# Gate projection of a hybrid decoder layer: four output-gate tiles in the input projection, output-projection products one at a time

## The edit

All 21 tiles go through the loop of `in_stage`; the last four are the gate tiles, and ScalarE's copy out of PSUM applies Silu to them. The steps at the end of that loop (the decay products, the square of the latents, the decay exponentials) keep their tile numbers, so that four tiles now come behind them. In the mixer the loads of the gate weights, the gain multiplications, the gate products, `take_z` and the Silu of unit 8 are gone. `delta_out` runs in units 4 to 7, the split of its rows (`delta_part` on ScalarE, `delta_rest` on GpSimd) in units 5 to 8, and the products of the first two output tiles with these rows come one chunk of the contraction (three products) to a unit, in units 7 to 14. Two smaller parts go with it: in the triangular inverse the masks of the first level are made for three heads before the last head's preparation, and TensorE waits for each head's preparation by itself; and in the norm behind the output projection the last square is made by ScalarE and summed by a TensorE product of its own. The diff leaves out lines that only declare semaphores.

```diff
@@ -53,7 +53,7 @@
 ROW_OF = tuple(range(QKV_T)) + (KI0, CQ0, CQ0 + 1, CKV0, CKV0 + 1) + tuple(range(Z0, Z0 + H))
-NIN = NPROJ - H
+NIN = NPROJ
 NEG = -1e30
@@ -237,7 +237,7 @@
                 act.wait_ge(summed, i + 1)
-                f(dest(i), bank(i)[:], ACT.Copy).then_inc(stored, 1)
+                f(dest(i), bank(i)[:], ACT.Silu if i > KI_AT + 4 else ACT.Copy).then_inc(stored, 1)
@@ -300,22 +300,25 @@
                 store(i - 2)
-                convolved(i - 6)
+                if i - 6 < QKV_T - 1:
+                    convolved(i - 6)
                 if i == 15:
...
                     log_of_gate()
-                if i >= 10 and i % 2 == 0:
+                if i in (10, 12, 14, 16):
                     roots((i - 10) // 2)
...
                     gate_exps()
-            act.wait_ge(stored, KI_AT + 3)
-            for c in range(2):
-                f(lsq[c], latent[c], ACT.Square).then_inc(lsq_s, 1)
+                if i == 16:
+                    act.wait_ge(stored, KI_AT + 3)
+                    for c in range(2):
+                        f(lsq[c], latent[c], ACT.Square).then_inc(lsq_s, 1)
+                if i == 18:
+                    decay()
             store(NIN - 2)
-            decay()
             store(NIN - 1)
@@ -432,9 +435,8 @@
                     convolve(i - 4)
-            gate_columns()
-            for j in range(NIN - 11, 2 * H):
-                normalise(j)
+                if i == 17:
+                    gate_columns()
             dve.wait_ge(decays, 1)
@@ -458,17 +460,17 @@
                     mm(t.bank[4][:], t.c(C_CENTRE), keys_i, start=True, stop=True).then_inc(mean, 1)
-                elif i == NIN - 1 and k == 1:
+                elif i == KI_AT + 4 and k == 1:
                     pe.wait_ge(g_s, 1)
...
                     mm(t.bank[5][:, 48:64], t.c(C_HALF0 + 1), early.g, start=True, stop=True).then_inc(cums, 1)
-                elif i == NIN - 1 and k == 2:
+                elif i == KI_AT + 4 and k == 2:
                     pe.wait_ge(csq_s, 1)
...
                     mm(t.bank[7][:], t.c(C_SAME), csq, start=True, stop=True).then_inc(lsum, 1)
-                elif i == NIN - 1 and k == 3:
+                elif i == KI_AT + 4 and k == 3:
                     for c in range(2):
@@ -585,6 +587,7 @@
             f(self.x_hi[:, c, :], self.x[:, c, :], ACT.Copy, scale=self.gain(c)).then_inc(self.x_high, 1)
+        f(self.y[:, DC - 1, :], self.x[:, DC - 1, :], ACT.Square).then_inc(self.last_squared, 1)
         self.split(act, self.OUT + 2)
@@ -664,7 +667,7 @@
         tt = self.t.nc.gpsimd.tensor_tensor
-        for c in range(DC):
+        for c in range(DC - 1):
             pool.wait_ge(self.out_stored, c + 1)
@@ -726,9 +729,11 @@
             if i == self.OUT:
-                pe.wait_ge(self.acc, DC - 1)
-                self.t.nc.tensor.matmul(self.t.bank[6][:], self.t.c(C_ONES), self.y[:, 0, :],
-                                        start=True, stop=True).then_inc(self.added, 1)
+                mm, ones = self.t.nc.tensor.matmul, self.t.c(C_ONES)
+                pe.wait_ge(self.last_squared, 1)
+                mm(self.t.bank[6][:], ones, self.y[:, DC - 1, :], start=True, stop=False)
+                pe.wait_ge(self.acc, DC - 2)
+                mm(self.t.bank[6][:], ones, self.y[:, 0, :], start=False, stop=True).then_inc(self.added, 1)
@@ -772,6 +777,7 @@
                   ((2, 12, 14), (2, 14, 16)), ((3, 0, 2), (3, 2, 4)), ((3, 4, 6), (3, 6, 8)), ((3, 8, 11), (3, 11, 13)))
+    DELTA_PART_AT = (5, 6, 7, 8)
     UNIT_BEST = {u: (3, 13 + u, 14 + u) for u in range(3)}
@@ -810,7 +816,6 @@
         lsq, log_inv = [row(2), row(3)], [row(i) for i in (8, 9, 10)]
-        zw = [ap[:, k:k + 2, :].rearrange("p c t -> p (c t)") for ap in (mix, front) for k in (0, 2)]
         zrow = [proj[:, Z0 + h, PAD:PAD + T] for h in range(H)]
@@ -846,8 +851,6 @@
                 sp.dma_start(buckets, a_in["buckets"]).then_inc(s["rel"], 16)
-                for h in range(2):
-                    sp.dma_start(zw[h], a_in["w_in"][NIN + h]).then_inc(s["z_in"], 16)
                 sp.wait_ge(s["strip_s"], 2)
@@ -862,10 +865,6 @@
                 sp.wait_ge(s["bias"], 16 * (P // COPIES))
-                sp.wait_ge(s["out"], NCH)
-                sp.wait_ge(s["z_in"], 32)
-                for h in range(2, H):
-                    sp.dma_start(zw[h], a_in["w_in"][NIN + h]).then_inc(s["z_in"], 16)
                 sp.wait_ge(s["up_out"], NUP)
@@ -891,14 +890,6 @@
-                def gain(h):
-                    w = zw[h].rearrange("p (c m) -> p c m", c=DC)
-                    nc.gpsimd.tensor_tensor(w, w, v[:, V_LN1:V_LN1 + DC].unsqueeze(2).to_broadcast([P, DC, P]),
-                                            ALU.mult).then_inc(s["z_gained"], 1)
-
-                pool.wait_ge(s["z_in"], 32)
-                gain(0)
-                gain(1)
                 for b in range(1, NB):
@@ -916,9 +907,6 @@
                 sum_bias(1)
-                pool.wait_ge(s["z_in"], 16 * H)
-                gain(2)
-                gain(3)
                 sum_bias(2)
@@ -929,8 +917,8 @@
                         tail.first_rest(pool, 1)
-                    if 10 <= u < 10 + H:
-                        tail.delta_rest(pool, u - 10)
+                    if u in DELTA_PART_AT:
+                        tail.delta_rest(pool, DELTA_PART_AT.index(u))
                 tail.gpsimd(pool)
@@ -1003,17 +991,18 @@
                         take_strip()
-                first_level(H - 1)
-                dve.wait_ge(s["prep"], H)
-
                 def level_mask(level, h):
...
-                for h in range(H):
+                for h in range(H - 1):
+                    dve.wait_ge(s["at"], h + 1)
                     level_mask(1, h)
+                first_level(H - 1)
+                level_mask(1, H - 1)
+                dve.wait_ge(s["prep"], H)
                 for level in range(1, LEVELS):
@@ -1075,13 +1064,10 @@
                     dve.wait_ge(s["oinv"], h + 1)
-                    dve.wait_ge(s["z_silu"], h + 1)
-                    link(stt(qeg[:, h, :], qk[:, h, :], v[:, V_GDN:V_GDN + 1], oinv[:, h, :], ALU.mult, ALU.mult))
-                    tt_(mix[:, h, :], qeg[:, h, :], proj[:, Z0 + h, PAD:PAD + T], ALU.mult).then_inc(s["delta_mixed"], 1)
-
-                def take_z(h):
-                    dve.wait_ge(s["z_summed"], h + 1)
-                    tt_(zrow[h], t.bank[3 - h % 2][:], inv, ALU.mult).then_inc(s["z"], 1)
+                    link(stt(oinv[:, h, :], qk[:, h, :], v[:, V_GDN:V_GDN + 1], oinv[:, h, :], ALU.mult, ALU.mult))
+                    tt_(mix[:, h, :], oinv[:, h, :], zrow[h], ALU.mult).then_inc(s["delta_mixed"], 1)
+
+                DELTA_OUT_AT = (4, 5, 6, 7)
@@ -1089,10 +1075,8 @@
                         logits(u + 2)
-                    if u in (1, 3, 5, 7):
-                        take_z(u // 2)
-                    if 9 <= u < 9 + H:
-                        delta_out(u - 9)
+                    if u in DELTA_OUT_AT:
+                        delta_out(DELTA_OUT_AT.index(u))
                     if u in UNIT_BEST:
@@ -1242,13 +1227,10 @@
                         tail.split(act, (u - 4) // 4)
-                    if u == 8:
-                        for h_ in range(H):
-                            act.wait_ge(s["z"], h_ + 1)
-                            a(zrow[h_], zrow[h_], ACT.Silu).then_inc(s["z_silu"], 1)
-                    if 10 <= u < 10 + H:
-                        act.wait_ge(s["delta_mixed"], u - 9)
-                        tail.delta_part(act, u - 10)
+                    if u in DELTA_PART_AT:
+                        h = DELTA_PART_AT.index(u)
+                        act.wait_ge(s["delta_mixed"], h + 1)
+                        tail.delta_part(act, h)
                 store(len(units) - 1)
@@ -1369,14 +1351,14 @@
                         up_project(2 * h + 3)
-                pe.wait_ge(s["prep"], H)
                 for level in range(1, LEVELS):
...
                             pe.wait_ge(s["level"], done - H + h + 1)
-                        elif h == 0:
+                        else:
+                            pe.wait_ge(s["prep"], h + 1)
                             pe.wait_ge(s["up_out"], NIDX)
@@ -1480,21 +1462,10 @@
-                def gate_products(h, cs):
-                    if cs[0] == 0:
-                        pe.wait_ge(s["z_gained"], h + 1)
-                        if h >= 2:
-                            pe.wait_ge(s["z"], h - 1)
-                    for c in cs:
-                        last = mm(t.bank[3 - h % 2][:], zw[h][:, c * P:(c + 1) * P], x[:, c, :], start=c == 0, stop=c == DC - 1)
-                    if cs[-1] == DC - 1:
-                        last.then_inc(s["z_summed"], 1)
-
-                Z_HALVES = [(h, range(k, k + DC // 2)) for h in range(H) for k in (0, DC // 2)]
+                DELTA_AT = {7: ((0, 0),), 8: ((0, 1),), 9: ((0, 2),), 10: ((1, 0),), 11: ((1, 1),), 12: ((1, 2),), 13: ((0, 3),), 14: ((1, 3),)}
```

(14 more changed lines are left out.)

## The computation

```python
h = rms_norm(x, ln1_g)                       # x: 512 tokens x 1024
proj = h @ w_in                              # q, k, v, z (512 columns each), a, b, c_q, c_kv, k_idx, w_idx
q, k, v = silu(conv(q, k, v))                # then q, k l2-normalised
o = gated_delta_rule(q, k, v, g, beta)       # 4 heads x 128, chunks of 64 tokens
o_a = rms_norm(o, norm_g) * silu(z)          # z is the output gate
o_b = sparse_attention(...)                  # 4 heads, top 128 keys of each query, softmax
x = x + concat([o_a, o_b]) @ w_out
x = x + peer_ffn(rms_norm(x, ln2_g))         # expert retrieval, about three quarters of the time
return rms_norm(x, final_g)
```

## Baseline

| | |
|---|---|
| median of 3 runs | 1626.18 us (1625.52 to 1629.09) |
| the profiled execution | 1625.32 us, span 1623.5 us |
| granted TensorE clock, mean | 0.995 |
| TensorE matmul busy | 1571.6 us, 97% |
| VectorE busy | 1303.5 us, 80% |
| ScalarE busy | 699.6 us, 43% |
| GpSimd busy | 618.4 us, 38% |

### Its profile

How to read it: one execution, slowest core, us unless ns; L and a number is a source line. 1 busy time by engine, 2 the same in 40 slices (tenths; PEclk the granted TensorE clock), 3 DMA queues, 4 the chain that set the end, 5 groups by cost and what they waited for, 6 DMA issues and landing times.

```text
span 1623.5 us, 26699 instructions
## 1 busy us (share of the span) xinstructions
PE 1571.6 (97%) x9221; PEld 1354.3 (83%) x9221; DVE 1303.5 (80%) x2391; ACT 699.6 (43%) x1113; POOL 618.4 (38%) x451
## 2 busy tenths in 40 slices
PE   7998899979999999999999999999999999999997
PEld 5775666558789999999999999998888888888886
DVE  6756679567525999999999999658888988888887
ACT  6674564463422434343444444433333333333334
POOL 3002343445304678787433333224332423222220
PEclk9999999999999999999999999999999999999999
DMA  4211020103234588889799999999999999999995
GB/s 160 98 39 57 3 66 1 52 27 104 92 143 134 169 284 295 278 278 289 239 361 357 349 346 346 347 335 389 392 389 390 387 377 389 387 361 342 363 362 191
DMA packets 149113, 404.47 MB, mean 249 GB/s; under 512 B 14177, under 2 KB 71777, under 8 KB 145569
## 3 DMA queue, kind: packets, MB, share of 16 engines
q1 hardware_dynamic: 108704, 243.93, 43.9%
q0 software_dynamic: 36864, 134.23, 21.5%
q10 hardware_dynamic: 3456, 25.17, 3.8%
HBM read 350.77 MB, written 52.51 MB: 248 GB/s over the span
## 4 chain that ended last, share of the span: by engine, by line
PE 56%; DVE 11%; issue 1%; ACT 0%; DMA 0%; POOL 0%; DVEq 0%; ACTq 0%
PE bank L1730 32%; PE bank L2264 7%; PE bank L2268 7%; PE bank L2265 7%; DVE own_waste L2046 3%; PE bank L2286 3%; DVE back L2097 1%; DVE rt_num L2068 1%; DVE rt_num L2061 1%; DVE rt_work L2062 1%; DVE rt_pos L2090 0%; DVE rt_pos L2087 0%; PE bank L2246 0%; DVE back L2118 0%; DVE rt_cand L2080 0%
## 5 line engine op out<-in xcount | busy, mean ns | idle before, releaser
L1730 PE MATMUL bank<-rt_u_parts,rt_w_hi 128*128 128x512 f32 x1536 | 369.2, 389 | 0.0
L2264 PE MATMUL bank<-hi_parts,rt_u_parts 128*128 128x384 f32 x1024 | 349.5, 341 | 0.0
L2265 PE MATMUL bank<-lo_parts,rt_u_parts 128*128 128x384 f32 x1024 | 342.4, 334 | 0.0
L1730 PEld LDWEIGHTS bank<-rt_u_parts,rt_w_hi 128*128 128x128 f32 x1536 | 288.1, 188 | 59.8
L1959 ACT ACTIVATE rt_u_parts<-raw 128x1024 fp32r<-128x1024 f32 x126 | 133.8, 1062 | 336.5 <-PE bank L2268 336.5
L1596 ACT ACTIVATE rt_u_parts<-raw 128x1024 fp32r<-128x1024 f32 x128 | 135.9, 1062 | 314.0 <-PE bank L1730 303.0
L2321 POOL DMA_INDIRECT qy<-v_dram,own_experts x128 | 136.7, 1068 | 341.5 <-DVE qy L1670 336.0
L2315 POOL DMA_INDIRECT h<-u_rows_dram,own_experts x128 | 177.0, 1383 | 224.4 <-DVE own_waste L2046 210.0
L2006 POOL TENSOR_TENSOR rt_u_parts<-raw,rt_u_parts 128x1024 fp32r<-128x1024 f32 x66 | 163.3, 2474 | 127.0 <-ACT rt_u_parts L1959 126.5
L1652 DVE TENSOR_TENSOR rt_u_parts<-raw,rt_u_parts 128x1024 fp32r<-128x1024 f32 x128 | 156.7, 1224 | 63.5 <-ACT rt_u_parts L1596 63.5
L2268 PE MATMUL bank<-hi_parts,rt_u_parts 128*128 128x384 f32 x1024 | 198.4, 334 | 1.2 <-DVE rt_u_parts L2039 1.2
(11 more groups left out here) (365 smaller groups left out, 2338.7 us busy)
## 6 DMA issues: line engine op xcount, KB each, us to landing
raw<-u_dram SPq DMA_DIRECT2D x128, 512.0 KB, 4.9
raw<-v_dram SPq DMA_DIRECT2D x128, 512.0 KB, 7.5
active_scratch<-rt_act SPq DMA_DIRECT2D x128, 192.0 KB, 5.6
gates_scratch<-front ACTq DMA_DIRECT2D x12, 1024.0 KB, 8.6
gates_scratch<-back ACTq DMA_DIRECT2D x12, 1024.0 KB, 8.3
front<-gates_scratch SPq DMA_DIRECT2D x8, 1536.0 KB, 12.6
front<-active_scratch SPq DMA_DIRECT2D x64, 192.0 KB, 9.9
back<-active_scratch SPq DMA_DIRECT2D x64, 192.0 KB, 7.4
```

Source lines behind the costliest of these rows:

```text
L1730: return mm(bank_of[b][z][:], left[:, b * P:(b + 1) * P], right[:, halves[z]], start=False, stop=stop)
L2264: mm(bank, u_hi[:, j % 2, chunk[c]], hi[:, c, 0:TD], start=c == 0, stop=False)
L2265: mm(bank, u_hi[:, j % 2, chunk[c]], lo[:, c, 0:TD], start=False, stop=False)
```

## Timing with the edit

Slower: a run takes 0.56% more time than it did.

| | before | changed |
|---|---|---|
| median | 1626.18 us | 1636.25 us |
| all runs | 1625.52 to 1629.09 us | 1634.31 to 1639.35 us |
| ratio, 95% interval | | 1.0056 (1.0045 to 1.0067) |
| span of the profiled execution | 1623.5 us | 1637.6 us |
| mean granted clock there | 0.995 | 0.985 |

The kernel is slower by 0.56%, some 9 us. The profiled execution of the changed kernel is the slowest of its five; the spans of the other four lie between 1632.5 and 1634.8 us.

What follows compares the result with a forecast made beforehand. TensorE was taken to bound both places, with other engines next in the attention. Added 23.3 us, less 16 us in the attention and 2 us in the inverse, gave 5.3 us slower: 1631.5 us, between 1625.5 and 1637 us.

Steps and rivals of the forecast that it cites:

- the forecast 16 us: Attention: the grouped output-projection tiles start some 16 us sooner relative to the stage, out of 27.5 us of TensorE work removed.
- the extra sum: Behind the output projection: the norm's extra sum was to cost 0.9 us.
- Four tiles of 5.44 us, 0.6 us for the last copy: Input projection: four gate tiles add 21.8 us, all on the path, and the last Silu copy 0.6 us, unhidden.
- About 2 us back in the triangular inverse: Triangular inverse: about 2 us back without GpSimd's gain multiplications, which slowed VectorE operations, and with the earlier masks.
- The attention starts 3.4 us sooner: Attention: first VectorE unit at 295.0 us; then about 2.4 us for each of three units, 1.4 us, 2.9 us for units 4-7.
- A wait of 3.5 us in unit 10: Attention, unit 10: TensorE waits 3.5 us for GpSimd's second weight rest, which follows unit 9.
- Slower VectorE while GpSimd runs, and a lower clock after idle TensorE: Attention: these two effects together cost about 3 us more.
- the forecast 21 us: Attention, VectorE units 0 to 8: unit 0 starts at 295.0 us and unit 8 near 316 us.
- the 19 us that the forecast had before this allowance: Attention: the return before about 3 us for slower VectorE and lower clock; 16 us was forecast with them.
- 12 us up to unit 8: Attention: VectorE's unit 8 starts near 316 us instead of 328 us.
- the break that ScalarE's Silu made in unit 8: Attention: the break of 4.8 us for Silu and its two table loads goes.
- The low clock: Attention: a lower clock after idle TensorE, forecast only within about 3 us together with slower VectorE beside GpSimd.

## Afterwards

### Why the range held and the middle was too low

The main cause of the measured outcome, 0.56% or some 9 us slower: four split gate tiles in the input projection add 22.4 us to the path, and in the attention, from which 27.5 us of TensorE work went, only 8.1 us came back; the triangular inverse gave back 4.05 us. With the delta work (VectorE's mix of the recurrence's output with the gate, the split of its rows, and their products) alone put back into its old units the attention gives back 17.5 us and the kernel is even with the one before (ratio 1.0008, interval 0.9999 to 1.0018). So the new places of the delta work make up 0.48 of the 0.56%.

The forecast was 1631.5 us, within 1625.5 to 1637 us, and the measured 1636.25 us lies 0.75 us inside the upper end. That it lies inside is in part luck. With 8.1 us for the attention in place of the forecast 16 us, and all else as forecast, the sum is 23.3 - 8.1 - 2 = 13.2 us, 1639.4 us, outside the range. Two misses of the other sign, 2.05 us more back in the inverse and 0.9 us that the extra sum did not cost, leave 10.3 us.

**Four tiles of 5.44 us, 0.6 us for the last copy: 22.4 us more.** Right. The mixer's first product moved by 22.4 us beyond the 1.5 us by which the two traces differed already, and with the four tiles left out the kernel was 23.6 us faster than the changed one, with an uncertainty of about 3 us.

**About 2 us back in the triangular inverse.** Right in the mechanism that it named, but half the measured size: 4.05 us came. 1.6 us of it lies up to the last head's preparation: before, GpSimd's gain multiplications ran beside VectorE, whose decay operations took 1.52 and 2.00 us there and take 0.42 us now. These are the lines of before:

```profile
158.03 3.93 POOL L896 TENSOR_TENSOR h<-h,vec 128x1024 f32<-128x1024 f32 x2
...
158.70 1.52 DVE L967 TENSOR_TENSOR qy<-raw,cst 128x256 f32<-128x256 f32 x1
...
160.25 2.00 DVE L968 TENSOR_TENSOR qy<-cst,qy 128x256 f32<-128x256 f32 x1
```

From there to level 1 another 0.4 us came back, with the earlier masks, which no run took away alone. The other 2.0 us is the clock, for which the forecast had no term here. Level 1 of the inverse before, on TensorE:

```profile
167.29 3.68 PE L1385 MATMUL bank<-qy,raw 64*64 64x64 f32 x64 [1.99 <-DVE raw L1012]
170.72 0.45 PE L1393 MATMUL bank<-front,qy 64*64 64x64 f32 x4
```

and after:

```profile
189.21 2.40 PE L1367 MATMUL bank<-qy,raw 64*64 64x64 f32 x64 [1.55 <-DVE qy L959]
191.41 0.31 PE L1375 MATMUL bank<-front,qy 64*64 64x64 f32 x4
```

The same 64 products took 3.68 us behind two waits of 1.5 and 2.0 us, and 2.40 us behind one of 1.55 us. The granted clock was 0.50 from 168 to 171 us before, and 1.00 from 189 to 191.4 us after.

**The attention starts 3.4 us sooner, and its units then go at VectorE's pace.** Right: from the last up-projection product to the first softmax unit 9.3 us instead of 12.8 us, and 2.4 us for each of the first two units. The third took 3.0 us where 2.4 us was forecast, and units 4 to 7 took 16.7 us where 11.6 us was.

**A wait of 3.5 us in unit 10 for the second weight rest.** Right, 3.48 us. With that rest moved forward the kernel was 0.38% faster, more than the wait alone.

**"Slower VectorE while GpSimd runs, and a lower clock after idle TensorE, cost about 3 us more", and so 16 us back in the attention.** This is the step that failed: 8.1 us came back. The two effects named are real, but their price was not 3 us:

- VectorE from unit 0 to unit 8 took 25.8 us (314.93 to 340.71) and not the forecast 21 us, 4.8 us more.
- TensorE waited 2.4 us in unit 7 for GpSimd's delta rest, for which the sum had no term. Of this wait and the half clock behind it 1.8 us was passed on, by the traces: unit 8's rows were ready on VectorE at 341.31 us, and TensorE took them at 343.07 us.
- The half clock behind the wait of unit 10 cost 2.8 us.

Together that is 9.4 us where 3 us was set. Against the 19 us that the forecast had before this allowance 10.9 us are missing, and the last 1.5 us is not assigned. Nor do the terms of the forecast add up to its 16 us: 12 us up to unit 8 (316 us instead of 328 us) and 4.8 us for the break that ScalarE's Silu made in unit 8, less 3.5 us and 3 us, is 10.3 us, and nothing is named for the other 5.7 us. With the terms as named the forecast would have been 1637.2 us. The time of this break did not come back whole either: with the delta work in its old units, VectorE's unit 8 to the first grouped tile took 35.8 us instead of 37.3 us, 1.5 us less, and in the changed kernel 36.5 us.

VectorE's slower part, with GpSimd beside it in units 6 and 7:

```profile
334.42 0.74 DVE L1067 SCALAR_TENSOR_TENSOR hi<-conv,vec,hi 128x512 f32<-128x512 f32 x1
335.20 0.69 DVE L1068 TENSOR_TENSOR h<-hi,proj 128x512 f32<-128x512 f32 x1
...
337.43 1.69 DVE L1067 SCALAR_TENSOR_TENSOR hi<-conv,vec,hi 128x512 f32<-128x512 f32 x1
339.15 1.64 DVE L1068 TENSOR_TENSOR h<-hi,proj 128x512 f32<-128x512 f32 x1
```

```profile
336.17 2.40 POOL L656 TENSOR_TENSOR conv_parts<-proj,conv_parts 128x1024 fp32r<-128x1024 f32 x1
338.53 1.71 POOL L661 TENSOR_TENSOR lo_parts<-h,hi_parts 128x512 fp32r<-128x512 f32 x1
```

The mix of unit 6 ran at 334.42 us, with GpSimd idle until 335.61 us, and took 0.74 and 0.69 us. In unit 7 the first operation of the mix began inside GpSimd's weight rest and ended 0.55 us behind it, and the next began inside the delta rest and ended 0.55 us behind that: 1.69 and 1.64 us. The change put all four mixes of VectorE into the units in which GpSimd has its bias sums (6.33 us), the first weight rest and the delta rests. With the sums cut to 8 columns the mix of unit 5 took 0.74 and 0.69 us in place of 0.97 and 1.64 us, and the kernel was 3.3 us faster than the same one with the sums whole, with an uncertainty of about 2 us (2.1 us in the traces). The Trainium skill, page "SBUF — State Buffer", section "SBUF: two separate sides", says that VectorE and GpSimd share one pair of ports, that a VectorE operation with two SBUF inputs and a GpSimd operation hold it for their whole length, and that the other one waits; the trace agrees, 1.69 us where 0.74 us is enough.

**The extra sum behind the output projection, 0.9 us.** Wrong: it cost nothing. TensorE spent the 0.86 us, and its wait for ScalarE at the first query tile of the second kind fell from 1.59 to 0.77 us; the stretch from the first grouped tile to that tile is 57.6 us in both.

**The low clock.** It was forecast only as a part of the 3 us. In fact TensorE ran at about half the clock from 317 to 346 us, and up to unit 7 this cost little: with 15.5 us of thrown-away products in units 0 to 8 the clock there was 0.94 instead of 0.51, TensorE's first product of unit 7 came 1.0 us sooner, and the kernel took the same time, ratio 1.0056 both times. In units 0 to 7 VectorE and GpSimd end last. In units 8 and 9 VectorE waited 2.0 us each for TensorE, and from unit 10 on TensorE itself ends last; there the same half clock made 2.56 us into 4.93 us.

What stays open: which part of the 0.48% (some 8 us, 9.4 us in the traces' attention) between the new and the old places is each of the mixes, the unit 7 wait and the unit 10 wait, since only the last was taken away alone (6 us by the ratios); why the products of unit 7 ran at the full clock in one execution and at half in another; and the 2.3 us by which the two profiled spans part behind the projections.

### What to carry to other kernels

When TensorE work leaves a stage, cost what is left by the other engines' queues in program order, with their operations stretched where VectorE and GpSimd run side by side; here 27.5 us of removed work was worth 8.1 us with one placement of the small pieces and 17.5 us with another. Place a helper engine's piece by the microseconds queued ahead of it and not by the number of units: one weight rest moved from unit 9 to unit 7 was worth 0.38% of the whole kernel, while the first delta rest, made in unit 5 for unit 7, still came 2.4 us late behind a weight rest of 2.40 us. In this kernel a granted clock of half speed cost time only where TensorE ended last, so test it by what it delays before filling the gaps.

### What the runs showed of the hardware

- One wait of TensorE of 3.48 us cost 6.3 us: the products behind it ran at the half clock (0.63 us for one that takes 0.40 us at the full clock) until about 360 us. The Trainium skill, page "TensorE: Matmul & The Clock Gate", section "What's actually happening", tells of two states, 1.2 and 2.4 GHz, with the lower one after idleness; the windows behind that wait agree, 0.50 from 355 to 360 us and 0.99 from 360 to 365 us in the changed kernel (the granted clock is the third number from the end):

```profile
355.00:360.00 5.00, 5.00 (x16) 3.58 (x15) 1.93 (x4) 1.20 (x4) 0.19 (x1) 0.50 0.28 99
360.00:365.00 5.00, 5.00 (x32) 3.76 (x30) 2.96 (x6) 2.79 (x8) 0.95 (x2) 0.99 0.00 0
```

- A VectorE operation with one tensor as input suffers beside GpSimd too: the scaling by the softmax total, 0.42 us for 384 columns with GpSimd idle (first line, changed kernel), took 2.31 us beside GpSimd's second weight rest in the kernel with the delta work in its old units (the other two lines). It ended 0.2 us behind that rest:

```profile
344.57 0.42 DVE L1063 TENSOR_SCALAR proj<-proj,gdn_total 128x384 f32<-128x384 f32 x1
```

```profile
339.83 2.79 POOL L656 TENSOR_TENSOR conv_parts<-proj,conv_parts 128x1024 fp32r<-128x1024 f32 x1
...
340.52 2.31 DVE L1063 TENSOR_SCALAR proj<-proj,gdn_total 128x384 f32<-128x384 f32 x1
```
